# The sample setup of a hybrid decoder step, taken out of its own stage and cut into steps inside attention's last two heads

## The chip, the cores and the metric

One NeuronCore of one Trainium2 chip runs the whole program. The metric is device time in microseconds (us): the median of three runs. The rows come from one further execution, taken with the profiler.

## The reference, cut to what matters

One layer works on 2048 prompt tokens and 8 decode samples of one new token each. The samples attend over 4096 cached positions that a page table finds.

```python
z = jnp.einsum('btd,de->bte', h, w_in)      # q latent | kv latent | rotary key | gates | pool input
q_lat = rmsnorm(z[..., OFF_Q:OFF_KV], q_norm_w); ckv = rmsnorm(z[..., OFF_KV:OFF_KR], kv_norm_w)
q = jnp.einsum('btq,qhd->bthd', q_lat, w_uq)                # q_rope = rope(q[..., NOPE:])
q_abs = jnp.einsum('bthd,khd->bthk', q_nope, w_uk)          # samples only
past_ckv = cache_ckv_l[page_table].reshape(db, -1, KV_LORA) # samples only
outs.append(wsum / cnt - u[..., lo:hi])                     # trailing means over 2, 4, 8, 16 positions
y = jnp.einsum('btgc,gcd->btgd', pooled, w_pool) + b_pool
return x + gate[:, None, :] * jnp.einsum('bte,ed->btd', mixed, w_out)   # mixed: attention | pool, gated
```

## The kernel before, in words

Four stages follow each other, each a block with its own semaphores; the next one starts when all engines have ended the last. **Front** projects the tokens and writes latents, gates and pool results to DRAM; it leaves the samples' projections z there. **Attention** runs over the 8 heads. **Setup of the samples** (the stage whose tiles are called smp_) runs next, and then **out**: 16 blocks of 128 tokens through w_out, with the attention of one sample woven into every two blocks.

A head of attention takes 40 turns, k = 0 to 39, one for each pair of a group I of 512 query columns and a block j of 128 keys (turns 0 to 3 are group 0, 4 to 11 group 1, 12 to 23 group 2, 24 to 39 group 3; the last four of a group are cut by the mask). In turn k PE forms the scores (three matmuls, lines 1258 to 1260) and then the values of turn k-2 (`mm3`, lines 108 to 110). ACT writes the exponential twice, as f32 (line 1004) and rounded (line 1005). The difference of the two is written by DVE in even turns (line 1172) and by POOL in odd ones (line 1101). The scores of turn k wait for ACT's turn k-2, the values of a turn for its difference. Every head but the last also carries the projections and maxima of the next head. Every group's result goes out through `keep_out` on ACT and `store` on SP.

The setup stage loads z, the page table, states and weights on the queues of SP and ACT (w_out in 8 chunks of 512 KB, four buffers), splits w_out into a rounded part (ACT, line 1513) and a rest (POOL line 1483, DVE line 1530), turns pages into row numbers, norms and rotates the samples' latents, sums the pool windows (line 1569), makes the queries, and multiplies the first 128 token columns by gate and reciprocal denominator. POOL's `gather` (line 1373) fetches the first sample's cache rows with indirect DMAs as soon as the row numbers are there. The out stage begins with `high(0, 0)` and `low(0, 0)`, which split the first columns, and then runs units u, eight per half block; its `turn_piece` steps transpose the gathered rows, and `keep` on ACT (even pieces) or DVE (odd pieces, line 1943) takes them out of PSUM. DVE starts its loop only when the rows `gate` and `fn_w` have landed (`tab_in`).

## Time and profile before

| what | before |
|---|---|
| median of 3 runs (range) | 1486.89 us (1486.41 to 1489.12) |
| the profiled execution: its time, its span | 1487.35 us, 1485.6 us |
| busy: PE, DVE, ACT, POOL | 90%, 48%, 48%, 29% |
| front | 0 to about 500 us |
| attention | to 1100.7 us |
| setup of the samples | 1103.2 to 1146 us |
| out | from 1146 us to the end |

Times within the span are counted from its start. PE is TensorE, PEld its weight loads, DVE VectorE, ACT ScalarE, POOL GpSimd, and SP the engine that issues most DMAs (SPq). An arrow in brackets names what ended the idle time before an instruction. PEclk is the granted TensorE clock as a share of 2.4 GHz. A row by window gives the window and its length, then busy time (and instructions) of PE, PEld, DVE, ACT and POOL, PEclk, the DMA engines' busy share and GB/s. A row by groups gives busy time and mean ns of one, then idle time before.

### The profile page before, as it was taken

To read this page: it belongs to the slowest core of one execution; us is meant where nothing else is said; L and a number is where in the kernel's file an instruction comes from. 1 tells how busy PE (TensorE), PEld (TensorE's weight loads), DVE (VectorE), ACT (ScalarE), POOL (GpSimd) and SP (SyncE) were. 2 spreads that over 40 slices of the span, in tenths; PEclk is the share of its full clock that TensorE was granted. 3 is DMA by queue.
4 is the path that set the end of the run, shared out by engine and by line. 5 is a ranking of instruction groups with operands and counts; after the bars stand their busy time and mean duration, and the time that the engine had idled before them with its cause. 6 is when DMAs were issued, how large, how long until landed. Compare 5 with 4: busy or idle time off the path is not lost. (4 is left out here: it accounts for less than half of the span.)

```text
span 1485.6 us, 23111 instructions
## 1 busy us (share of the span) xinstructions
PE 1341.1 (90%) x8141; PEld 1088.9 (73%) x8141; DVE 717.0 (48%) x1274; ACT 714.4 (48%) x1337; POOL 428.2 (29%) x416
## 2 busy tenths in 40 slices
PE   5699999999994799999999899999964999999987
PEld 1389999999993567777777677777742666666655
DVE  1622332323323776766676566666316245444443
ACT  3534444454232566666666475756753232333322
POOL 1020111101113234343434243434325333333310
PEclk9699999999996999999999999999985899999999
DMA  9541121202114000000000000000036765665620
GB/s 368 205 134 47 51 74 51 66 30 69 31 36 159 5 8 5 16 4 17 5 16 4 14 8 12 8 9 8 11 86 232 211 189 181 170 162 183 186 70 31
DMA packets 86825, 117.75 MB, mean 79 GB/s; under 512 B 17720, under 2 KB 69221, under 8 KB 84544
## 3 DMA queue, kind: packets, MB, share of 16 engines
q1 hardware_dynamic: 67704, 72.65, 17.3%
q0 software_dynamic: 3456, 25.17, 4.6%
q10 hardware_dynamic: 15568, 18.65, 3.7%
q8 instruction: 60, 0.98, 0.3%
q14 instruction: 37, 0.30, 0.1%
HBM read 90.70 MB, written 25.98 MB: 79 GB/s over the span
## 5 line engine op out<-in xcount | busy, mean ns | idle before, releaser
L1101 POOL TENSOR_TENSOR pt_lo<-pt,pt_hi 128x512 fp32r<-128x512 f32 (+2 forms) x160 | 171.3, 1070 | 259.3 <-ACT pt_hi L1005 259.0
L1004 ACT ACTIVATE pt<-att_ps_s 128x512 f32<-128x512 f32 (+1 forms) x320 | 170.3, 532 | 147.3 <-PE att_ps_s L1260 79.1
L1161 DVE TENSOR_REDUCE mx<-att_ps_p 128x1 f32<-128x512 f32 (+2 forms) x300 | 177.4, 607 | 95.7 <-PE att_ps_p L1230 76.1
L108 PE MATMUL front_ps_u<-h_hi,w_hi 128*128 128x256 f32 x768 | 220.3, 287 | 0.0
L109 PE MATMUL front_ps_u<-h_lo,w_hi 128*128 128x256 f32 x768 | 217.0, 283 | 0.0
L110 PE MATMUL front_ps_u<-h_hi,w_lo 128*128 128x256 f32 x768 | 215.5, 281 | 0.0
L1172 DVE TENSOR_TENSOR pt_lo<-pt,pt_hi 128x512 fp32r<-128x512 f32 (+1 forms) x160 | 122.0, 763 | 98.5 <-ACT pt_hi L1005 96.8
L1005 ACT ACTIVATE pt_hi<-att_ps_s 128x512 fp32r<-128x512 f32 (+1 forms) x320 | 169.4, 529 | 0.0
L110 PEld LDWEIGHTS front_ps_u<-h_hi,w_lo 128*128 128x128 f32 x768 | 145.4, 189 | 0.0
L108 PEld LDWEIGHTS front_ps_u<-h_hi,w_hi 128*128 128x128 f32 x768 | 144.5, 188 | 0.5
L109 PEld LDWEIGHTS front_ps_u<-h_lo,w_hi 128*128 128x128 f32 x768 | 144.3, 188 | 0.5
L108 PE MATMUL att_ps_o<-pt_hi,v_hi 128*128 128x512 f32 (+1 forms) x320 | 127.0, 397 | 9.7 <-DVE pt_lo L1172 8.4
L108 PE MATMUL out_ps_y<-wo_hi,mixed_hi 128*128 128x512 f32 x272 | 121.7, 448 | 12.0 <-POOL mixed_lo L1883 11.4
L1258 PE MATMUL att_ps_s<-q_hi,k_hi 97*128 97x512 f32 (+1 forms) x320 | 119.2, 372 | 4.2 <-issue 4.2
L1259 PE MATMUL att_ps_s<-q_lo,k_hi 96*128 96x512 f32 (+1 forms) x320 | 118.1, 369 | 0.0
L1260 PE MATMUL att_ps_s<-q_hi,k_lo 96*128 96x512 f32 (+1 forms) x320 | 117.7, 368 | 0.0
L109 PE MATMUL att_ps_o<-pt_lo,v_hi 128*128 128x512 f32 (+1 forms) x320 | 117.0, 366 | 0.0
L110 PE MATMUL att_ps_o<-pt_hi,v_lo 128*128 128x512 f32 (+1 forms) x320 | 117.0, 366 | 0.0
L1230 PE MATMUL att_ps_p<-k_hi,q_hi 96*128 96x512 f32 (+2 forms) x300 | 111.5, 396 | 3.4 <-DVE mx L1161 2.6
L109 PE MATMUL out_ps_y<-wo_lo,mixed_hi 128*128 128x512 f32 x272 | 109.4, 402 | 0.0
L110 PE MATMUL out_ps_y<-wo_hi,mixed_lo 128*128 128x512 f32 x272 | 109.2, 401 | 0.0
L486 POOL TENSOR_TENSOR win<-u_ext 128x256 f32<-128x256 f32 (+3 forms) x32 | 20.5, 640 | 290.6 <-ACT gate_p L404 290.5
(325 smaller groups left out, 2603.8 us busy)
## 6 DMA issues: line engine op xcount, KB each, us to landing
x_rows<-in_x_prompt_dram SPq DMA_DIRECT2D x32, 512.0 KB, 4.2
ada<-in_ada_w_dram SPq DMA_DIRECT2D x8, 1024.0 KB, 13.1
out_dram<-y ACTq DMA_DIRECT2D x16, 512.0 KB, 8.6
w_raw<-in_w_in_dram SPq DMA_DIRECT2D x8, 976.0 KB, 8.5
ada_gate<-in_ada_w_dram POOLq DMA_DIRECT2D x8, 512.0 KB, 5.3
pool_scratch<-mixed SPq DMA_DIRECT2D x32, 128.0 KB, 1.9
gate_att_scratch<-gate_a SPq DMA_DIRECT2D x16, 256.0 KB, 2.4
att_scratch<-o_cols SPq DMA_DIRECT2D x32, 128.0 KB
```

The costliest lines, as they stand in the source:

```text
L108: pe.matmul(out, lhs[0], rhs[0], start=first, stop=False)
L109: pe.matmul(out, lhs[0], rhs[1], start=False, stop=False)
L110: return pe.matmul(out, lhs[1], rhs[0], start=False, stop=last)
L1004: act.activation(pt[:, k % 2, 0:n], ps_s[:, k % 2, 0:n], ACT.Exp, scale=SCALE)
L1005: act.activation(ph[0][:, k % 4, 0:n], ps_s[:, k % 2, 0:n], ACT.Exp, scale=SCALE).then_inc(exp_done, 1)
L1101: pool.tensor_tensor(ph[1][:, k % 4, 0:n], pt[:, k % 2, 0:n], ph[0][:, k % 4, 0:n].bitcast(F32), ALU.subtract).then_inc(p_lo_ready[1], 1)
L1161: dve.tensor_reduce(mx[:, I % 2, r, c:c + 1], chunk_bank(g, n)[:, 0:width], AX.X, ALU.max).then_inc(chunk_read, 1)
L1172: dve.tensor_tensor(ph[1][:, k % 4, 0:n], pt[:, k % 2, 0:n], ph[0][:, k % 4, 0:n].bitcast(F32), ALU.subtract).then_inc(p_lo_ready[0], 1)
L1230: last = pe.matmul(chunk_bank(g, n)[:, 0:width], q[slot][0][0:QK, at:at + P], kk[slot][0][0:QK, c * 512:c * 512 + width], start=True, stop ...
L1258: pe.matmul(out, kk[slot][0][0:QK + 1, keys], q[slot][0][0:QK + 1, cols], start=True, stop=False)
L1259: pe.matmul(out, kk[slot][0][0:QK, keys], q[slot][1][0:QK, cols], start=False, stop=False)
L1260: last = pe.matmul(out, kk[slot][1][0:QK, keys], q[slot][0][0:QK, cols], start=False, stop=(j < GRP * I))
```

## The change

The setup stage is gone. Its root-mean-square of the samples is taken in the front stage. Its other work stands as steps in the loops of attention's head 6 (H-2) and head 7 (H-1), the last one: a dictionary or a comparison with k says after which turn an engine does which step. SP loads w_out in head 6 (8 chunks into 8 places, no reuse) and the other inputs at the start of head 7; DVE no longer takes part in the split of w_out, POOL subtracts all eight chunks. PE's steps (`setup(k)`) stand ahead of the scores of their turn. They use PSUM tiles of attention that the last head has free, and tiles in SBUF are moved so that the new ones fit. Reciprocals of the denominators are taken per group (`divide`); that of the last group, the two SiLUs and the pool product move into the out stage, as do the loads of `crow` and `wuv_s`, while the load of `gate` moves ahead. The first gather is issued after POOL's turn 36. The first columns are split at turns 27 and 30. The core of the diff:

```diff
         scale_x(2 + b, b)
+    act.wait_ge(zs_ready, 1)
+    act.wait_ge(x_squared, 4)
+    act.activation(junk[0:DB, 0:QL], zs[0:DB, 0:QL], ACT.Square, accum_out=s_stat[:, 0:1])
+    act.activation(junk[0:DB, OFF_KV:OFF_KR], zs[0:DB, OFF_KV:OFF_KR], ACT.Square,
+                   accum_out=s_stat[:, 1:2]).then_inc(zs_squared, 1)
+    act.wait_ge(zs_var_ready, 1)
+    act.activation(s_stat[:], s_stat[:], ACT.Sqrt).then_inc(zs_sd_ready, 1)
     peeled(act, HALF, lambda i: [body(2 * i + e, e) for e in range(2)])
...
         x_rstd(2 + b, b)
+    dve.wait_ge(zs_squared, 1)
+    dve.tensor_scalar(s_stat[:, 0:1], s_stat[:, 0:1], 1.0 / QL, EPS, ALU.mult, ALU.add)
+    dve.tensor_scalar(s_stat[:, 1:2], s_stat[:, 1:2], 1.0 / KVL, EPS, ALU.mult, ALU.add).then_inc(zs_var_ready, 1)
+    dve.wait_ge(zs_sd_ready, 1)
+    dve.reciprocal(s_stat[:], s_stat[:])
     dve.wait_ge(tab_in, 96)
...
+WO_HIGH = {(H - 2, 22 + 4 * c): c for c in range(4)}
+WO_HIGH.update({(H - 1, 4 + 4 * c): 4 + c for c in range(4)})
+WO_LOW = {(H - 2, 25 + 4 * c): c for c in range(4)}
+WO_LOW.update({(H - 1, 7 + 4 * c): 4 + c for c in range(4)})
...
+    def store_last():
+        sp.wait_ge(ot_ready, NGRP * H)
...
+        sp.dma_start(att_heads[:, H - 1:H, cols], ot[0:VD, LASTG % 2, :].unsqueeze(1)).then_inc(att_last, 16)
+        sp.dma_start(den_heads[:, H - 1:H, cols], ot[VD:VW, LASTG % 2, :].unsqueeze(1)).then_inc(att_last, 16)
...
+    def load_wo():
+        sp.wait_ge(vh_ready, H)
+        sp.wait_ge(k_done, NGRP * H)
+        for c in range(KC):
+            sp.dma_start(wo_raw[:, c, :], w_out[:, c, :]).then_inc(wo_in[c], 16)
...
+    def load_setup():
+        sp.wait_ge(pv_done, NT * (H - 1))
+        sp.wait_ge(q_lo_ready, NGRP * H)
+        sp.dma_start(page_i[:], t["page_table"]).then_inc(page_in, 16)
+        sp.dma_start(spread[:], t["c_spread"]).then_inc(page_in, 16)
+        sp.dma_start(quarter[:], t["c_quarter"]).then_inc(page_in, 16)
+        sp.dma_start(z[:], zs_d[0:DB, :]).then_inc(z_in, 16)
...
+            sp.dma_start(state[:, at:at + w - 1, :], prev[:, PREV + 1 - w:, g * P:(g + 1) * P]).then_inc(state_in, 16)
...
+        sp.dma_start(wuq_s[:], t["w_uq"].rearrange("a (c p) h d -> p (a c) (h d)", p=P)).then_inc(s_w_in, 16)
+        sp.dma_start(wuk_s[:], t["w_uk"].rearrange("a k h d -> (a k) (h d)")).then_inc(s_w_in, 16)
+        sp.dma_start(wp_s[:], t["w_pool"].rearrange("a g c d -> c (a g) d")).then_inc(s_w_in, 16)
...
+        sp.dma_start(gate[:], gate_d[DB, :].partition_broadcast(P)).then_inc(gate_in, 16)
...
+        sp.wait_ge(att_out[I % 2], 32 * (2 * (H - 1) + I // 2 + 1))
+        sp.dma_start(den[:, I, :], den_rows[:, I]).then_inc(den_in, 16)
+        sp.wait_ge(rden_ready, I + 1)
+        sp.dma_start(rden_rows[:, I], den[:, I, :]).then_inc(rden_out, 16)
+        sp.wait_ge(rden_out, 16 * (I + 1))
     def body(h, e):
...
+            if isinstance(h, int) and h == H - 2 and I == 2:
+                load_wo()
+            if isinstance(h, int) and h == H - 1:
+                if I == 0:
+                    load_setup()
+                if I == 2:
+                    sp.wait_ge(s_lat_ready, 1)
+                    sp.dma_start(o[5].rearrange("a b s k -> (a b s) k"), s_lat[:, OFF_KV:OFF_KR]).then_inc(out_done, 16)
...
+                store_last()
+            else:
+                store(h, I)
+            if isinstance(h, int) and h == H - 1 and I < LASTG:
+                divide(I)
+                if I == 0:
+                    load_cols(sp, first_raw, first_gate, first_rec, slice(0, P), out_r_in0)
     load_weights(0)
     sp.dma_start(kr[:], kr_out).then_inc(kr_in, 16)
     for c in range(NGRP):
...
+    sp.wait_ge(gate_in, 16)
 @block.scalar
 def _(act):
...
+    def wo_high(c):
+        act.wait_ge(wo_in[c], 16)
+        act.activation(wo[0][:, c, :], wo_raw[:, c, :], ACT.Copy).then_inc(wo_hi_ready, 1)
+    def first_high():
+        act.wait_ge(out_gated, 1)
+        act.activation(first_hi[:], first_raw[:], ACT.Copy).then_inc(out_hi_ready, 1)
...
             exponentials(h, k)
+            if isinstance(h, int) and (h, k) in WO_HIGH:
+                wo_high(WO_HIGH[h, k])
+            if isinstance(h, int) and h == H - 1 and k == 27:
+                first_high()
             if k == 1:
...
+    def wo_low(c):
+        pool.wait_ge(wo_hi_ready, c + 1)
+        pool.tensor_tensor(wo[1][:, c, :], wo_raw[:, c, :], wo[0][:, c, :].bitcast(F32), ALU.subtract).then_inc(wo_lo_ready, 1)
+    def first_gated():
+        pool.wait_ge(out_r_in0, 16 * LOADS)
+        pool.tensor_tensor(first_gate[:], first_gate[:], first_rec[:], ALU.mult).then_inc(gate_divided, 1)
+        pool.wait_ge(gate_divided, 1)
+        pool.tensor_tensor(first_raw[:, 0:NG, :], first_raw[:, 0:NG, :], first_gate[:], ALU.mult).then_inc(out_gated, 1)
+    def first_low():
+        pool.wait_ge(out_hi_ready, 1)
+        pool.tensor_tensor(first_lo[:], first_raw[:], first_hi[:].bitcast(F32), ALU.subtract).then_inc(out_lo_ready, 1)
...
+        pool.wait_ge(q_lo_ready, NGRP * H)
+        pool.memset(qr[:], 0.0)
...
+        pool.memset(new_col[:], MASKED).then_inc(zeroed, 1)
...
+    def first_gather():
+        pool.wait_ge(setup_dve, 9)
+        pool.wait_ge(pool_dve, 6)
+        pool.wait_ge(out_done, 64)
+        pool.wait_ge(rden_out, 16 * 3)
+        gather(pool, 0, 0)
...
+            if isinstance(h, int) and (h, k) in WO_LOW:
+                wo_low(WO_LOW[h, k])
+            if isinstance(h, int) and h == H - 1:
+                if k == 2:
+                    clear()
+                if k == 24:
+                    first_gated()
+                if k == 30:
+                    first_low()
+                if k == 36:
+                    first_gather()
             if exists(h + 1, H):
                 for what, n in side[k]:
...
+        ins.then_inc(setup_dve, 1)
+        return step[0]
+    def pages(k):
+        if k == 6:
+            dve.wait_ge(page_in, 48)
+            dve.tensor_copy(page_f[:], page_i[:]).then_inc(page_step, 1)
+        if k == 9:
+            dve.wait_ge(page_turned, 1)
+            dve.tensor_copy(page_c[:], ps_k[0:NPG, 0:DB]).then_inc(page_step, 1)
+        if k == 11:
+            dve.wait_ge(page_turned, 2)
+            dve.tensor_scalar(page_x[:], ps_k[:, DB:2 * DB], quarter[:], None, ALU.add).then_inc(page_ready, 1)
+    def divide(I):
...
+    def latents(k):
+        if k == 7:
...
+        if k == 8:
...
+            dve.wait_ge(rot_step, 2)
+            dve.scalar_tensor_tensor(out=s_lat[:, OFF_KV:OFF_KR], in0=z[:, OFF_KV:OFF_KR], scalar=s_stat[:, 1:2],
+                                     in1=qn_w[:, QL:], op0=ALU.mult, op1=ALU.mult).then_inc(s_lat_ready, 1)
+        if k == 12:
+            dve.wait_ge(setup_pe, 1)
+            dve.tensor_copy(lat_c[:], ps_q[:, 0:3 * DB].rearrange("p (c b) -> p c b", c=3))
+            kept(dve.tensor_copy(krt[:], ps_q[0:ROPE, 3 * DB:4 * DB]))
...
+        if k in (10, 12, 13, 14):
+            g = (10, 12, 13, 14).index(k)
+            at = sum((2 << i) - 1 for i in range(g))
+            if g == 0:
...
+            last = dve.tensor_reduce(wsum[:, g * P:(g + 1) * P], state[:, at:at + (2 << g) - 1, :].rearrange("b s c -> b c s"),
+                                     AX.X, ALU.add)
+            if g == NG - 1:
+                last.then_inc(pool_dve, 1)
+        if k == 15:
+            dve.wait_ge(pool_dve, 1)
+            dve.tensor_tensor(wsum[:], wsum[:], u, ALU.add).then_inc(pool_dve, 1)
...
+            for g in range(NG):
...
+                last = dve.scalar_tensor_tensor(out=wsum[:, cols], in0=wsum[:, cols], scalar=1.0 / (2 << g), in1=u[:, cols],
+                                                op0=ALU.mult, op1=ALU.subtract)
+            last.then_inc(pool_dve, 1)
+        if k == 23:
+            dve.wait_ge(pool_pe, 1)
+            dve.tensor_copy(pool_c[:], ps_p[:, 0, 0:NG * DB].rearrange("p (g b) -> p g b", g=NG)).then_inc(pool_dve, 1)
...
+        if k == 16:
+            dve.wait_ge(setup_pe, 2)
+            kept(dve.tensor_copy(qrow[:].rearrange("b h d -> b (h d)").rearrange("b (k n) -> b k n", k=2),
+                                 ps_p[0:DB, :, 0:H * QK // 2]))
+        if k == 17:
+            dve.wait_ge(setup_dve, 2)
+            dve.tensor_tensor(s_rot[:, :, 0:16], qrow[:, :, NOPE + 16:QK],
...
+            dve.wait_ge(setup_dve, 3)
+            kept(dve.tensor_tensor(qrow[:, :, NOPE:QK], qrow[:, :, NOPE:QK],
...
+            dve.wait_ge(setup_dve, 4)
+            kept(dve.tensor_tensor(qrow[:, :, NOPE:QK], qrow[:, :, NOPE:QK], s_rot[:], ALU.add))
+        if k == 20:
...
+            kept(dve.tensor_copy(wuk_t[:].rearrange("p h k -> p (h k)").rearrange("p (a n) -> p a n", a=2), ps_p[0:NOPE]))
+        if k == 24:
...
+            for g in range(GRP):
+                last = dve.tensor_copy(qr[g * ROPE:(g + 1) * ROPE, :, g, :],
...
+            kept(last)
+        if k == 29:
+            dve.wait_ge(setup_pe, 5)
+            kept(dve.tensor_copy(qabs[:], ps_q[:, 0:H * DB].rearrange("p (h b) -> p b h", h=H)))
...
                 split(h, k)
+            if isinstance(h, int) and h == H - 1:
+                pages(k)
+                latents(k)
+                windows(k)
+                sample_queries(k)
+                for I, at in enumerate((11, 19, 31)):
+                    if k == at:
+                        divide(I)
...
+    def setup(k):
+        if k == 7:
+            pe.wait_ge(m_kept, NGRP * H)
+            pe.wait_ge(page_step, 1)
+            pe.transpose(ps_k[0:NPG, 0:DB], page_f[:], ident[0:DB, 0:DB]).then_inc(page_turned, 1)
+        if k == 9:
+            pe.wait_ge(page_step, 2)
+            pe.matmul(ps_k[:, DB:2 * DB], spread[:], page_c[:], start=True, stop=True).then_inc(page_turned, 1)
+        if k == 10:
...
+            pe.wait_ge(s_lat_ready, 1)
+            for c in range(3):
+                pe.transpose(ps_q[:, c * DB:(c + 1) * DB], s_lat[:, c * P:(c + 1) * P], ident[0:DB, 0:DB])
+            pe.transpose(ps_q[0:ROPE, 3 * DB:4 * DB], s_lat[:, OFF_KR:LA], ident[0:DB, 0:DB]).then_inc(setup_pe, 1)
+        if k in (13, 14):
...
+            pe.wait_ge(s_w_in, 48)
+            pe.wait_ge(setup_dve, 1)
...
+            for c in range(QC):
+                last = pe.matmul(ps_p[0:DB, i, 0:H * QK // 2], lat_c[:, c, :],
+                                 wuq_s[:, c, i * H * QK // 2:(i + 1) * H * QK // 2], start=(c == 0), stop=(c == QC - 1))
+            if i == 1:
+                last.then_inc(setup_pe, 1)
+        if k == 18:
+            pe.wait_ge(setup_dve, 2)
+            for i in range(H):
+                last = pe.transpose(ps_p[0:NOPE, i // 4, (i % 4) * P:(i % 4 + 1) * P], wuk_s[:, i * NOPE:(i + 1) * NOPE], ident[:])
+            last.then_inc(setup_pe, 1)
+        if k == 21:
+            pe.wait_ge(pool_dve, 3)
+            pe.wait_ge(setup_dve, 6)
+            for g in range(NG):
+                last = pe.transpose(ps_p[:, 0, g * DB:(g + 1) * DB], wsum[:, g * P:(g + 1) * P], ident[0:DB, 0:DB])
+            last.then_inc(pool_pe, 1)
+        if k == 22:
+            pe.wait_ge(setup_dve, 5)
+            pe.wait_ge(page_ready, 1)
...
+                last = pe.transpose(ps_k[0:ROPE, (H + i) * DB:(H + i + 1) * DB], qrow[:, i, NOPE:QK], ident[0:DB, 0:DB])
+            last.then_inc(setup_pe, 1)
+        if k == 26:
+            pe.wait_ge(pool_dve, 4)
+            for g in range(NG):
+                last = pe.matmul(ps_p[0:DB, 0, g * P:(g + 1) * P], pool_c[:, g, :], wp_s[:, g, :], start=True, stop=True)
+            last.then_inc(pool_pe, 1)
+        if k == 27:
+            pe.wait_ge(setup_dve, 7)
+            for i in range(H):
+                last = pe.matmul(ps_q[:, i * DB:(i + 1) * DB], wuk_t[:, i, :], qn_c[:, i, :], start=True, stop=True)
+            last.then_inc(setup_pe, 1)
+        if k == 31:
+            pe.wait_ge(setup_dve, 8)
+            for n in range(DB):
...
+                last = pe.matmul(ps_q[0:H, P + n:P + n + 1], qr[0:ROPE, n, 0, :], krt[:, n:n + 1], start=False, stop=True)
+            last.then_inc(setup_pe, 1)
...
+            if isinstance(h, int) and h == H - 1:
+                setup(k)
             scores(h, e, k)
...
+    sp.dma_start(crow[:].rearrange("p b k -> p (b k)"),
+                 o[5].rearrange("a b s k -> (a b s k)").partition_broadcast(P)).then_inc(tab_in, 16)
+    sp.dma_start(wuv_s[:], t["w_uv"].rearrange("a k h d -> (a k) (h d)")).then_inc(tab_in, 16)
     sp.dma_start(fn_w[:], t["final_norm_w"].partition_broadcast(P)).then_inc(tab_in, 16)
+    sp.wait_ge(att_last, 32)
+    sp.dma_start(den[:], den_rows[:, LASTG]).then_inc(den_in, 16)
     for b in range(2):
         load_x(b, b)
+    sp.wait_ge(rden_ready, 1)
+    sp.dma_start(rden_rows[:, LASTG], den[:]).then_inc(rden_out, 16)
+    sp.wait_ge(rden_out, 16)
     peeled(sp, DB, body)
     sp.wait_ge(lo_ready, NB)
     sp.dma_start(gs, gate_d[0:DB, :]).then_inc(gs_in, 16)
...
+    act.activation(z[:, LA + OFF_GP:DIN], z[:, LA + OFF_GP:DIN], ACT.Silu).then_inc(silu_ready, 1)
     peeled(act, DB // 2, lambda i: [body(2 * i + e, e) for e in range(2)])
     squares(NB - 1, 1, P)
...
+    dve.wait_ge(silu_ready, 1)
+    dve.tensor_tensor(mixed[:, DATT:], mixed[:, DATT:], z[:, LA + OFF_GP:DIN], ALU.mult).then_inc(pool_step, 1)
+    dve.wait_ge(den_in, 16)
+    dve.reciprocal(den[:], den[:]).then_inc(rden_ready, 1)
+    dve.wait_ge(tab_in, 48)
     peeled(dve, DB // 2, lambda i: [body(2 * i + e, e) for e in range(2)])
```

## Rows read from the trace of the kernel before

**Rows 1.** Busy time by window: last head, setup stage, out stage
```profile
1044.90:1099.20 54.30, 53.65 (x267) 42.23 (x266) 13.26 (x22) 40.24 (x86) 21.57 (x21) 1.00 0.05 11
1103.20:1146.00 42.80, 15.67 (x99) 9.75 (x99) 24.76 (x46) 12.85 (x17) 16.27 (x12) 0.58 0.75 248
1146.00:1485.60 339.60, 302.65 (x1952) 222.06 (x1952) 149.71 (x217) 101.95 (x164) 99.07 (x78) 0.97 0.53 154
```

**Rows 2.** Timeline at the edges of the setup stage
```profile
1099.14 0.59 ACT L1018 ACTIVATE o_cols<-att_ps_o 65x512 f32<-65x512 f32 x1 [1.24 <-PE att_ps_o L110]
...
1100.28 0.44 SPq L955 DMA_DIRECT2D den_scratch<-o_cols  x1
...
1116.02 1.03 POOL L1373 DMA_INDIRECT cr<-in_cache_krope_dram,s_page_x  x1 [0.30 <-issue]
...
1143.18 1.96 DVE L1530 TENSOR_TENSOR wo_lo<-wo_raw,wo_hi 128x1024 fp32r<-128x1024 f32 x1 [1.32 <-ACT wo_hi L1513]
...
1146.06 0.38 SPq L1360 DMA_DIRECT2D raw_cols<-att_scratch  x1
...
1149.61 0.79 PE L108 MATMUL out_ps_y<-wo_hi,mixed_hi 128*128 128x512 f32 x1 [11.44 <-POOL mixed_lo L1883]
```

**Rows 3.** Timeline of two turns in the last head, one POOL's, one DVE's
```profile
1066.86 0.39 PE L1258 MATMUL att_ps_s<-q_hi,k_hi 97*128 97x512 f32 x1
...
1068.26 0.40 PE L1258 MATMUL att_ps_s<-q_hi,k_hi 97*128 97x512 f32 x1
...
1070.37 0.46 PE L108 MATMUL att_ps_o<-pt_hi,v_hi 128*128 128x512 f32 x1
...
1068.26 0.59 ACT L1005 ACTIVATE pt_hi<-att_ps_s 128x512 fp32r<-128x512 f32 x1
...
1070.29 0.69 DVE L1172 TENSOR_TENSOR pt_lo<-pt,pt_hi 128x512 fp32r<-128x512 f32 x1 [2.12 <-ACT pt_hi L1005]
...
1068.93 1.29 POOL L1101 TENSOR_TENSOR pt_lo<-pt,pt_hi 128x512 fp32r<-128x512 f32 x1 [1.86 <-ACT pt_hi L1005]
```

**Rows 4.** Instruction groups of the setup stage, shapes kept apart
```profile
L1483 POOL TENSOR_TENSOR wo_lo<-wo_raw,wo_hi 128x1024 fp32r<-128x1024 f32 x4 | 10.6, 2661 | 0.7 <-ACT wo_hi L1513 0.6
L1513 ACT ACTIVATE wo_hi<-wo_raw 128x1024 fp32r<-128x1024 f32 x8 | 8.2, 1051 | 17.7 <-DMA wo_raw<-in_w_out_dram 9.4 <-DVE wo_lo L1530 7.3 <-POOL wo_lo L1483 1.0
...
L1569 DVE TENSOR_REDUCE s_wsum<-state 8x128 f32<-8x1920 f32 x1 | 3.5, 3489 | 0.0
...
L1597 DVE COPY s_wuk_t<-smp_ps_t 64x1024 f32<-64x1024 f32 x1 | 1.2, 1205 | 0.0
...
L1582 DVE COPY s_q<-smp_ps_s 8x768 f32<-8x768 f32 x1 | 0.9, 936 | 0.0
...
L1577 DVE SCALAR_TENSOR_TENSOR s_wsum<-s_wsum,s_z 8x128 f32<-8x128 f32 x4 | 0.9, 274 | 0.0
...
L1573 DVE TENSOR_TENSOR s_wsum<-s_wsum,s_z 8x512 f32<-8x512 f32 x1 | 0.7, 678 | 0.0
...
L1554 DVE SCALAR_TENSOR_TENSOR s_lat<-s_z,s_stat,s_qn_w 8x256 f32<-8x256 f32 x1 | 0.5, 473 | 0.0
```

**Rows 5.** Tile cr: from issue to landing, all eight gathers
```profile
DMA to landing us min/median/max: 8.9/10.7/12.9
```

**Rows 6.** Windows of 1 us around PE's stall in the out stage
```profile
1159.00:1160.00 1.00, 0.32 (x2) 0.00 (x0) 0.00 (x0) 0.00 (x0) 0.94 (x1) 1.00 1.03 377
...
1161.00:1162.00 1.00, 0.00 (x0) 0.00 (x0) 0.00 (x0) 0.69 (x1) 0.84 (x2) 0.99 1.01 377
1162.00:1163.00 1.00, 0.17 (x1) 0.17 (x2) 0.69 (x1) 0.37 (x1) 0.69 (x2) 0.50 1.12 353
...
1168.00:1169.00 1.00, 1.00 (x4) 0.82 (x3) 0.00 (x0) 0.00 (x0) 0.00 (x0) 0.60 1.05 419
```

**Rows 7.** Timeline of POOL at the start of the out stage
```profile
1158.67 1.27 POOL L1877 TENSOR_TENSOR gate_cols<-gate_cols,rec_cols 128x512 f32<-128x512 f32 x1 [8.56 <-DMA rec_cols<-rden_scratch]
```

**Rows 8.** Chain of waits at the start of the out stage
```profile
1149.77 12.29 DMA fn_w<-in_final_norm_w_dram
```

515 lines of the change are left out of this document (183 added, 332 removed).

## The prediction

> **What bounds the kernel now.** I read the busy time by window first. The setup stage takes 42.8 us, in which PE is busy for 15.67 us at a granted clock of 0.58. PE is busy for 53.65 of the 54.3 us of the last head and for 302.65 of the 339.6 us of the out stage [rows 1]. So PE bounds what lies on either side, and the setup stage is a hole for it. The timeline gives the edges of the hole: attention's last copy ends on ACT at 1099.73, SP's last issue at 1100.72, the setup's last instruction at 1145.14, the out stage's first issue comes 0.92 later, at 1146.06, and its first matmul at 1149.61 [rows 2].
>
> Next the timeline of two turns in the last head, since that is where the steps go. Count from the start of a turn's scores. PE's next scores follow after 1.40 us, ACT is done after 1.99, POOL's difference of an odd turn ends after 3.36, and PE takes the values up after 3.51. DVE's difference, in an even turn that starts at 1068.26, ends after 2.72 [rows 3]. The reader should see two things. PE has nothing to spare, so whatever it does more makes the head longer. And the other engines run far behind it: a DVE step put after the difference of turn k ends 2.72 us plus its own length d after the scores of turn k started, while PE's step ahead of turn k+1 is due after 1.40, ahead of k+2 after 2.80, ahead of k+4 after 5.60.
>
> **The stage that goes.** The last head still ends with ACT's copy and SP's two issues. SP no longer waits for them to land. With the 0.92 us that a change of stage took, the out stage would start at 1100.72 + 0.9 = 1101.6 if the heads kept their length, against 1146.06. That is 44.4 us gained. I keep all other terms against this.
>
> **PE's own steps.** All matmuls and transposes of the setup stage come into the last head. 15.67 us at 0.58 of the clock [rows 1] are 9.1 us at the full one: +9.1. At most they cost 15.7, if their length comes from something other than the clock. ACT, DVE and POOL get that much more slack.
>
> **PE's waits for DVE.** Here I think the change loses most. With the durations of rows 4 (page copies 0.15, latent copies 0.3, estimates after the smallest of them, 0.27):
> - ahead of turn 7 PE waits for `page_f` of DVE's turn 6: 2.72 + 0.15 - 1.40 = 1.5;
> - ahead of turn 9 for `page_c`, which stands behind two products for the latents in DVE's turn 8, each under 0.47: 2.72 + 0.8 + 0.15 - 1.40 = 2.3;
> - ahead of turn 13 for the latent copies of turn 12: 2.72 + 0.3 - 1.40 = 1.6;
> - ahead of turn 18 for `qrow` of turn 16. From turn 14 on DVE does its difference, the sum over 15 rows (3.49), one addition (0.68), four products (1.10), the next difference (0.69) and the copy (0.94): 2.72 + 3.49 + 0.68 + 1.10 + 0.69 + 0.94 = 9.6, due at 5.60: 4.0;
> - ahead of turn 21 for `wuk_t` of turn 20 (1.21): 2.72 + 1.21 - 1.40 = 2.5.
>
> Together +11.9. The steps at 22, 26, 27 and 31 wait for DVE work three turns back or already waited for: nothing. If DVE is late at those places for other reasons too, values wait as well; if ACT ran ahead of the row I read, each wait shrinks. I take 3 and 16 as ends [rows 3, 4].
>
> **ACT and POOL.** A chunk of w_out costs ACT 1.05 us and POOL 2.66 (2.4 when DVE is quiet) [rows 4]. In head 6 a turn is longer, as PE also does the maxima of head 7, so most of the eight steps there are hidden; +1.0, from 0 to 4. In head 7 the one after turn 4 falls where ACT has no cover yet: +1.0. The others, the first columns' split and the gating fall within PE's waits or steps above, which cover them; without that cover each POOL one would cost 1.29 + 2.66 - 2.80 = 1.15. The gather is issued after turn 36, where PE has no more steps: two issues of 1.0 and 0.3 between [rows 2] put POOL's next difference 1.1 late: +1.1.
>
> The GPSIMD Engine Reference of the Trainium skill (Specifications) says that GpSimd shares its SBUF interfaces with VectorE and that instructions with two SBUF inputs contend. The rows of the setup stage, 2.66 us here and 1.96 for the same tile on DVE, agree with it; by that rule DVE's differences beside the eight chunks would be a little slower too.
>
> **SP's queue.** At the start of head 7 SP issues some 20 loads, each 0.4 to 0.5 us [rows 2], so 10 us, and the first store of the head is queued behind them, then the denominators of group 0, for which DVE waits at turn 11. That turn is some 12 us into the head plus the waits above: hidden, if only just. Attention's loads are few, so the queues are empty. The front's added squares and root stand where PE has long sums to do: 0.
>
> **The clock.** PE stood still from 1159.32 to 1162.83. The granted clock was still 0.99 in the microsecond from 1161, 0.50 in the next, and 0.60 in the one from 1168, so it came back at 1168.8 [rows 6]. Some 6.0 us of work ran at 1.2 instead of 2.4 GHz: 3.0 us lost. The wait of 4.0 us ahead of turn 18 is as long as that standstill: +3.0 for one such fall, from 0 to 6.
>
> **The start of the out stage.** Before, DVE began when `fn_w` landed at 1162.06 [rows 8], 16.0 us after the stage's start. POOL saw the columns' last load land at 1158.67, 12.6 us after it [rows 7], so the last 1 MB (`gate`, `fn_w`) took 3.4 us. Now 1.25 MB stand there (`crow`, `wuv_s`, `fn_w`): 4.2 us, so 16.8. The tail of the first gather, issued some 5 us before the stage starts and landing 8.9 to 12.9 later [rows 5], lies in front of it: +1. Behind it comes the last group's denominator load and its reciprocal: +1.5. DVE begins 19.3 us into the stage instead of 16.0: +3.3, from 0 to 10. PE starts 3.5 us sooner within the stage, as `mixed_lo` is ready, but it then waits longer for DVE's first piece, so that gives nothing.
>
> **The sum.** -44.4 + 9.1 + 11.9 + (1.0 + 1.0 + 1.1) + 3.0 + 3.3 = -14.0. The profiled execution took 1487.35 (its span and 1.75 around it), so 1473.35; it is 0.46 above the median, which gives 1472.9, rounded to 1473 us.
>
> **The rivals.**
> - *The steps fit as they are spread.* DVE, ACT and POOL have idle time of 41, 14 and 33 us in the last head [rows 1]. If the waits come to 3 us, the clock holds and the gather has landed: -44.4 + 9.1 + 3.0 + 1.0 + 0 = -31.3, so 1456. For it: many steps stand several turns apart. Against it: the five places above don't.
> - *The gather comes too late.* It used to have the setup stage to land in. If it shares the queues with the columns and takes twice the 12.9 us, PE stands at the first transposed piece until 20 us into the stage. Up to DVE's piece, which would else be free at 20, follow six units of 0.70 and three groups of transposes of 0.35, 5.3 us, at half rate after so long a standstill 10.5: +10 on top of 1473, so 1483.
> - *The clock stays low through the steps: slower than before.* From turn 7 to turn 27 there are 20 turns of 1.40, 28 us, and 9.1 us of steps. At half rate they cost 37 more. A turn then takes 2.8, so DVE's waits (11.9) and the single fall (3.0) go: 1473 + 37 - 14.9 = 1495. It decides once some 28 us at half rate, which lose 14, come on top of the first fall. For it: waits of 1.5 to 4 us come every three turns. Against it: PE's share there stays near 70%, and the clock held for over 2 us of standing, up to 1162 [rows 6]. The Trainium skill, in TensorE: Matmul & The Clock Gate (A second HAM failure mode), tells of a kernel whose short idle times between groups of matmuls made the clock go back and forth; by that rule some of this price would be paid.
>
> **How the numbers follow.** A run tells a change from none from about 0.2%, 3 us. My sum gets 0.45, the steps that fit 0.3, the late gather 0.12, the low clock 0.07, and 0.06 is left over. Of that I give 0.04 to faster, 0.02 to no change. Faster: 0.45 + 0.3 + 0.12 + 0.04 = 0.91; slower: 0.07; same: 0.02. The range goes from 1453 (a little below the second case, for a clean head 6 as well) to 1484, the late gather.
>
> **What would show it.** In the new profile: the last head lasting about 77 us instead of 54, with PE idle ahead of its steps at turns 7, 9, 13, 18 and 21, the longest before the eight transposes of `wuk_s`; PEclk below 1 once in that head; the out stage's first matmul some 23 us after 1101.6 and its DVE loop 19 us after the stage's start. The forecast is wrong if PE's idle time in the last head is under 5 us, if the clock falls more than twice, or if the first unit's pieces wait for the gather.

## The result and the profile after

The changed kernel takes 1491.78 us (median of 7 runs, 1489.71 to 1497.91) where the kernel before took 1486.41 on the same chip: 1.0041 of it, 95% interval 1.0023 to 1.0059. It is slower by 0.4%; 1473 was forecast. The profiled execution happened to be the longest, 1497.91, with a span of 1496.1. By windows, head 7 from its turn 1 to the last value product, and the out stage (columns as in [rows 1]):

```profile
1052.89:1148.17 95.28, 77.86 (x360) 58.10 (x358) 38.31 (x62) 44.57 (x90) 38.50 (x33) 0.82 0.21 55
1153.97:1496.10 342.13, 304.40 (x1952) 224.08 (x1952) 151.39 (x219) 103.27 (x166) 93.84 (x77) 0.95 0.50 154
```

Against [rows 1]: the hole is gone, but the head takes 95.3 us where it took about 53 and 77 were expected, and its mean granted clock is 0.82 instead of 1.00. PE is idle for 17.4 us of it. The edges, from the timelines of SP and PE, against [rows 2]:

```profile
1149.45 0.42 SPq L1080 DMA_DIRECT2D den_scratch<-o_cols  x1
...
1153.97 0.41 SPq L918 DMA_DIRECT2D raw_cols<-att_scratch  x1
...
1154.01 0.77 PE L108 MATMUL out_ps_y<-wo_hi,mixed_hi 128*128 128x512 f32 x1 [5.84 <-PEq L94]
```

From the end of SP's last issue to the first of the out stage 4.1 us pass, not 0.9. Next, PE's timeline at the five places that the prediction named, turns 7, 9, 13, 18 and 21 (in brackets the idle time ahead of the instruction, and what ended it):

```profile
1062.84 0.16 PE L1634 MATMUL att_ps_k<-ident,s_page_f 8*32 8x8 f32 x1 [2.55 <-DVE s_page_f L1419]
...
1070.03 0.27 PE L1637 MATMUL att_ps_k<-s_page_c,s_spread 32*128 32x8 f32 x1 [2.35 <-DVE s_page_c L1422]
...
1080.46 0.48 PE L1650 MATMUL att_ps_p<-s_wuq,s_lat_c 128*8 128x384 f32 x1 [1.82 <-issue]
...
1097.11 0.42 PE L1657 MATMUL att_ps_p<-ident,s_wuk 128*64 128x128 f32 x1 [5.19 <-DVE s_q L1485]
...
1108.95 0.24 PE L1663 MATMUL att_ps_p<-ident,s_wsum 8*128 8x8 f32 x1 [4.36 <-DVE s_wuk_t L1501]
```

The reader should see that the places are right and that the five sum to 16.3 us, not 11.9. Windows of 4 us show what the clock did in between (it is the third figure from the end):

```profile
1060.00:1064.00 4.00, 1.45 (x8) 0.98 (x7) 1.22 (x6) 1.95 (x5) 1.26 (x1) 1.00 0.37 99
1072.00:1076.00 4.00, 4.00 (x17) 2.94 (x17) 1.01 (x4) 0.92 (x3) 1.00 (x1) 0.50 0.01 4
1092.00:1096.00 4.00, 0.00 (x0) 0.00 (x0) 3.93 (x7) 0.79 (x2) 2.83 (x2) 0.85 0.00 0
1096.00:1100.00 4.00, 2.89 (x11) 2.46 (x12) 2.35 (x6) 0.00 (x0) 0.00 (x0) 0.50 0.00 0
1104.00:1108.00 4.00, 0.59 (x3) 0.15 (x1) 3.02 (x2) 0.95 (x2) 3.12 (x2) 1.00 0.03 9
1112.00:1116.00 4.00, 4.00 (x29) 3.37 (x28) 0.53 (x2) 0.66 (x2) 0.88 (x1) 0.50 0.00 0
1124.00:1128.00 4.00, 4.00 (x15) 3.20 (x15) 0.00 (x0) 2.37 (x4) 1.28 (x1) 0.69 0.01 4
```

Each standstill is paid twice: PE does nothing in it, and behind it PE is busy at 0.50 of the clock, doing half the work. In windows of 1 us there are six such stretches between 1064 and 1130, not one, each of 3.5 to 10 us. One can add up, window by window, PE's busy time multiplied by what the clock lacks to 1. From 1053 to 1150 that gives 15.6 us lost; for the last head of the kernel before it gives 0.0.

The sixth fall, near 1125, has no standstill ahead of it. It stands behind sixteen matmuls of eight columns, the step of turn 27; the sixteen one-column matmuls of the last step, 9 us later, left the clock at 1.00:

```profile
1122.47 1.95 PE L1680 MATMUL att_ps_q<-s_qn_c,s_wuk_t 64*128 64x8 f32 x16
...
1131.68 0.20 PE L1685 MATMUL att_ps_q<-s_lat_c,s_qabs 128*8 128x1 f32 x2
```

DVE's and POOL's timelines show why DVE was later than worked out:

```profile
1066.33 2.36 POOL L1299 TENSOR_TENSOR wo_lo<-wo_raw,wo_hi 128x1024 fp32r<-128x1024 f32 x1
...
1104.79 2.34 POOL L1299 TENSOR_TENSOR wo_lo<-wo_raw,wo_hi 128x1024 fp32r<-128x1024 f32 x1
```

```profile
1067.51 1.74 DVE L1405 TENSOR_TENSOR pt_lo<-pt,pt_hi 128x512 fp32r<-128x512 f32 x1 [4.34 <-ACT pt_hi L1186]
...
1104.98 2.69 DVE L1405 TENSOR_TENSOR pt_lo<-pt,pt_hi 128x512 fp32r<-128x512 f32 x1 [1.98 <-ACT pt_hi L1186]
```

DVE's difference, else 0.69, ends at 1069.25 and 1107.67: 0.56 and 0.54 after POOL's chunk beside it has ended (1068.69, 1107.13). The two overlapped by 1.18 and 2.15 us, and the end came the same time after POOL's in both: DVE isn't slowed by a share, most of its work seems to be done when POOL is through. The sum over 15 rows, which has one input, takes 3.62 beside such a chunk, 3.61 in the same place without it (e4 below) and 3.49 before [rows 4].

Last, the chain of waits at the start of the out stage, against [rows 7, 8]:

```profile
1158.05 4.23 SPq L1875
...
1162.32 7.75 DMA last_den<-den_scratch
...
1171.06 8.17 DMA rden_scratch<-last_den
1179.24 0.02 issue
1179.26 0.39 SPq L918
...
1181.47 10.54 DMA rec_cols<-rden_scratch
```

`last_den`, the last group's denominators, is issued behind `fn_w` and lands 16.1 us into the stage; DVE stands until then and PE stands 7.9 us for its first piece. The columns of block 2 wait for the reciprocals' store: issued at 1179.26, 25 us into the stage.

### The profile page after: what moved, and what is told of

It is laid out like the page before. It is cut to its first block and busy times, and to the rows that moved or that the text cites. A ratio compares the mean times of both kernels' runs of the same rounds, so it can differ in the third digit from the quotient of the medians.

```text
span 1496.1 us, 23107 instructions
## 1 busy us (share of the span) xinstructions
PE 1354.3 (91%) x8141; PEld 1099.7 (74%) x8141; DVE 726.4 (49%) x1273; ACT 712.1 (48%) x1336; POOL 434.9 (29%) x420
## 5 line engine op out<-in xcount | busy, mean ns | idle before, releaser
L1405 DVE TENSOR_TENSOR pt_lo<-pt,pt_hi 128x512 fp32r<-128x512 f32 (+1 forms) x160 | 136.6, 854 | 114.0 <-ACT pt_hi L1186 112.7
L1609 PE MATMUL att_ps_s<-q_hi,k_hi 97*128 97x512 f32 (+1 forms) x320 | 122.4, 383 | 4.4 <-issue 4.4
```

The costliest lines, as they stand in the source:

```text
L1405: dve.tensor_tensor(ph[1][:, k % 4, 0:n], pt[:, k % 2, 0:n], ph[0][:, k % 4, 0:n].bitcast(F32), ALU.subtract).then_inc(p_lo_ready[0], 1)
L1609: pe.matmul(out, kk[slot][0][0:QK + 1, keys], q[slot][0][0:QK + 1, cols], start=True, stop=False)
```

## The experiments

The ratios are to the kernel before, timed on the same chip in the same set; the runs e1 to e4 are one set, e5 to e8 another, e9 to e11 a third, e12 a fourth. Between runs of different sets the ratios are to be compared, not the medians. Where parts of a run are compared, I use two frames that every trace has: from the store of the third group of head 6 to that of its fourth (it holds head 6's w_out steps of turns 29 to 37), and from there to the last store (head 7). The change of stage runs from the end of SP's last issue in attention to its first in the out stage; the out stage from there to the end.

| run | median us | ratio (95%) | head 6 | head 7 | change | out |
|---|---|---|---|---|---|---|
| before | 1486.4 | 1 | 26.36 | 50.75 | (45.3) | 339.5 |
| after | 1491.8 | 1.0041 (1.0023–1.0059) | 28.67 | 93.08 | 4.10 | 342.1 |
| e1 again | 1492.8 | 1.0039 (1.0021–1.0057) | 28.67 | 93.03 | 4.27 | 343.6 |
| e2 fillers | 1483.7 | 0.9976 (0.9962–0.9991) | 28.66 | 85.36 | 4.16 | 339.4 |
| e3 gather in out | 1494.6 | 1.0050 (1.0032–1.0068) | 28.67 | 94.04 | 1.46 | 346.8 |
| e4 no low part | 1485.3 | 0.9993 (0.9974–1.0012) | 26.36 | 87.00 | 4.27 | 342.0 |
| e5 low by DVE | 1487.5 | 0.9991 (0.9974–1.0008) | 26.35 | 88.99 | 4.01 | 343.3 |
| e6 spaced | 1482.5 | 0.9954 (0.9935–0.9973) | 28.70 | 79.22 | 4.32 | 341.7 |
| e7 e5+e6+gather | 1471.5 | 0.9879 (0.9858–0.9901) | 26.35 | 77.69 | 1.47 | 341.5 |
| e8 out order | 1490.5 | 1.0020 (1.0004–1.0036) | 28.69 | 92.56 | 4.12 | 340.2 |
| e10 fixed | 1463.0 | 0.9836 (0.9814–0.9857) | 26.35 | 68.59 | 1.48 | 340.3 |
| e11 in fours | 1466.0 | 0.9851 (0.9826–0.9877) | 26.35 | 69.49 | 1.47 | 341.8 |
| e9 all | 1459.0 | 0.9800 (0.9778–0.9823) | 26.35 | 68.50 | 1.47 | 337.7 |
| e12 all, fours | 1457.8 | 0.9804 (0.9786–0.9821) | 26.36 | 65.93 | 1.55 | 336.5 |

The last four columns are in us, from one profile each, and "gather" in e7 is the first gather issued at turn 29. The frames are sharp: in the fourteen profiles head 6 is 26.36 or 28.67, give or take 0.03. The medians scatter by 2 to 3 us; the kernel before had 1487.65, 1487.67, 1488.32 and 1488.86 in the four sets of experiments.

**e1, the change again.**

> The changed kernel once more, unaltered. In its profile the store of the first group of the running head ended 4.2 us later than before at 575 us, long before the moved steps, and head 6 was 2.3 us longer. If those 4.2 us are the price of the added squares and root in the front, a second profile shows them again (span about 1494 to 1496). If they are what one execution differs from the next by, it shows them at 0 to 2 and a span near 1490. In both cases the median stays 1.003 to 1.006 of the kernel before, and the granted clock falls five to seven times in the last head.

The span is 1491.0, and the store that starts at 579.2 us in the first profile starts at 574.0 (before: 575.0); in the other runs it starts anywhere from 575.6 to 579.1. So 4 us is what executions differ by. No cost of the squares in the front can be seen, though there is only one profile of the kernel before, and a cost under some 2 us would hide in this scatter. Head 6 and head 7 repeat to 0.05 us, and so do PE's five waits; the six falls come again, and the sum of lost clock is 15.6 us again.

**e2, fillers in the waits.** One of five places:

```
 def busy(n, out):
     for _ in range(n):
         pe.matmul(out, kk[1][0][0:QK, 0:P], q[1][0][0:QK, 0:256], start=True, stop=True)
 if k == 18:
+    busy(36, ps_q[:, 256:512])
     pe.wait_ge(setup_dve, 2)
```

> 126 more matmuls of 128x256, whose results nobody reads, are put ahead of the waits of turns 7 (20), 9 (20), 13 (14), 18 (36) and 21 (36) of the last head; at 2.4 GHz they take 0.107 us each, 13.5 us together, inside waits that took 16.3. Theory 1, the clock: of the 42.2 us by which the last head grew, 16.3 are waits, 9.1 the steps at full speed and the remaining 16.8 are work done at half rate after each wait. With PE never standing the clock stays near 1.00, the last head takes 78 to 82 us instead of 95, and the kernel comes out 13 to 17 us faster than the change: 1475 to 1479 where the change is at 1492, faster than the kernel before by 8 to 12. Theory 2, the steps themselves: their transposes and small matmuls are as long at full clock as at half, so the rest of 16.8 is in them and in DVE's lateness; then the last head keeps its 95 us give or take 3 and the kernel is within 3 us of the change, or slower by up to 13 where the fillers do not fit into the waits.

```profile
1068.00:1072.00 4.00, 4.00 (x14) 2.89 (x14) 0.41 (x2) 1.53 (x4) 0.99 (x1) 0.50 0.01 4
...
1088.00:1092.00 4.00, 3.30 (x28) 3.10 (x26) 3.96 (x7) 0.00 (x0) 1.98 (x2) 1.00 0.00 0
1092.00:1096.00 4.00, 3.75 (x21) 3.22 (x22) 2.32 (x7) 1.63 (x4) 0.00 (x0) 1.00 0.00 0
...
1120.00:1124.00 4.00, 4.00 (x31) 3.14 (x30) 4.00 (x3) 1.08 (x2) 2.64 (x2) 0.79 0.02 4
```

Work that nobody reads made the kernel 9 us faster than the change and 0.24% faster than before. Four of the five waits are as long as they were, within 0.1 us, if fillers and idle time are added (at turn 18 4.3 us of fillers and 0.95 idle, against 5.19). That of turn 9 is 3.96 instead of 2.35: PE came to it at full speed and had to wait for DVE all the same. The clock holds at 1.00 from 1076 to 1121. Two falls are left: one behind turn 9, where 1.57 us of the wait came uncovered, and one near 1122, this time behind the one-column matmuls. Theory 1 holds, with half the size: 7.7 us of head 7 instead of 13 to 17. The sum of lost clock fell from 15.6 to 5.1 us, and 1.6 us of the 10.5 went into the longer wait of turn 9: half rate had hidden that much of it. The steps' own length can be read here, nearly all at full clock, their spans added: 0.2 + 0.4 + 0.5 + 2.9 + 1.1 + 0.4 + 0.6 + 1.0 + 2.0 + 2.0 = 11.1 us.

**e3, the gather in the out stage.** `gather(pool, 0, 0)` moves from turn 36 to the first line of POOL's out stage.

> The first gather is issued at the head of the out stage by POOL instead of after turn 36 of the last head; all else as in the change. Theory 1: attention's block cannot close before the gather has landed, which makes the 4.1 us between SP's last issue and the first of the out stage; with the gather gone from there it takes 0.9 to 1.3 again (3 us gained), and POOL's difference of turn 37 is 1 us earlier; but the first piece of the cache then waits for a gather that lands 9 to 13 us after the issue, so PE stands 5 to 9 us more in the first unit: in all 0 to 8 us slower than the change. Theory 2: the 4.1 us are the turnover of a stage that now allocates and releases more; they stay, and the kernel is slower by the whole 5 to 9.

```profile
1147.69 0.42 SPq L1080 DMA_DIRECT2D den_scratch<-o_cols  x1
1149.57 0.41 SPq L918 DMA_DIRECT2D raw_cols<-att_scratch  x1
```

```profile
1163.43 0.47 PE L2142 MATMUL out_ps_c<-ident,cr 128*128 128x128 f32 x1 [11.32 <-DMA cr<-in_cache_krope_dram,s_page_x]
```

The change of stage falls from 4.2 to 1.5 us, so the rest of it was the gather landing. The out stage grows by 3.3 to 4.7, and head 7 is 1.0 longer, with a seventh fall of the clock. The kernel is 2 us slower than e1, within theory 1's 0 to 8. PE's stall of 11.3 us is 3.4 more than the change's 7.9, where I had expected 5 to 9 more: the change's stall for the denominators covered the rest.

**e4, the low part of w_out left out.** `wo_low` is not called, and PE multiplies by `wo[0]` twice.

> POOL's eight differences for the low part of w_out are left out, and the out stage multiplies by the high part twice, so as many matmuls run; ACT's eight copies stay. Theory 1: GpSimd and VectorE slow each other down where both run two-input operations (DVE's difference of a turn took 1.7 to 2.8 us beside such a chunk instead of 0.69), and these late differences are part of what PE waits for: then head 6 gets back its 2.3 us, DVE's difference returns to a mean of 0.77 us, the waits of turns 18 and 21 shrink by 1 us each or more and with them a clock fall; 5 to 9 us faster than the change. Theory 2: the chunks are hidden behind PE and its own waits are made by DVE's long sums alone: 0 to 2 us faster.

PE's waits at turns 9, 18 and 21, of its timeline:

```profile
1060.75 0.37 PE L1635 MATMUL att_ps_k<-s_page_c,s_spread 32*128 32x8 f32 x1 [1.24 <-DVE s_page_c L1420]
...
1086.54 0.42 PE L1655 MATMUL att_ps_p<-ident,s_wuk 128*64 128x128 f32 x1 [4.51 <-DVE s_q L1483]
...
1096.42 0.26 PE L1661 MATMUL att_ps_p<-ident,s_wsum 8*128 8x8 f32 x2 [2.36 <-DVE s_wuk_t L1499]
```

Head 6 gets back exactly its 2.31 us and head 7 6.08; the kernel is 7.5 us faster than the change. Of the 6.08 4.1 are shorter waits, and the sum of lost clock is 2.1 smaller (13.5). The five waits are 2.56, 1.24, 1.46, 4.51 and 2.36, 12.1 together: the prediction's sum was 11.9. Three of them are near their terms (1.46, 4.51 and 2.36 for 1.6, 4.0 and 2.5). The first two, forecast at 1.5 and 2.3, are 1.1 too long and 1.1 too short and cancel by luck. What the sum lacked was POOL's hold on DVE.

**e5, the low part by DVE**, in sixteen halves behind DVE's even turns.

```
-pool.tensor_tensor(wo[1][:, c, :], wo_raw[:, c, :], wo[0][:, c, :].bitcast(F32), ALU.subtract)
+dve.tensor_tensor(wo[1][:, c, half], wo_raw[:, c, half], wo[0][:, c, half].bitcast(F32), ALU.subtract)
```

> The low part of w_out is taken by DVE, in sixteen halves of 128x512 behind its own difference of an even turn, instead of by POOL in eight differences of 128x1024; nothing else is changed. Theory 1: what cost time in the run without the low part is that DVE's difference cannot run beside a two-input operation of POOL (2.80 us beside POOL's 2.35, ending 0.56 after it). A DVE half takes about 0.69 and fits between its own difference and POOL's: head 6 is 26.4 us between the stores of its last two groups again instead of 28.7, and most of the 7.5 us of the run without the low part come back: 4 to 7 us faster than the change. Theory 2: it is the work itself, whoever does it, that crowds the queue in front of PE's steps; DVE then is later still at turns 9, 18 and 21 (0.7 each), and the kernel is 0 to 3 us slower than the change.

Head 6 is at 26.35 again with the whole work done: it was the overlap, not the amount. In head 7 4.1 of 6.1 us come back. Here POOL was held up:

```profile
1082.86 4.43 POOL L1294 TENSOR_TENSOR pt_lo<-pt,pt_hi 128x512 fp32r<-128x512 f32 x1 [2.70 <-ACT pt_hi L1186]
```

instead of 1.28, and PE's values stood 2.99 us for it. It began beside DVE's sum over 15 rows, beside which the change's took 1.28, and ended behind a half (1085.50 to 1086.17) that was queued behind that sum. That the hold goes both ways fits this, but what kept POOL from 1082.86 to 1085.50 isn't shown. The ratios give 7.1 us over e1 and the medians 5.3; theory 1 said 4 to 7.

**e6, the steps spaced.** An excerpt; all steps move likewise, each three turns or more behind what it needs:

```
-if k in (10, 12, 13, 14):            # DVE's sums, the last one 3.5 us long
+for g, c0, c1 in {10: [(3, 0, 64)], 12: [(2, 0, P), (0, 0, P)], 14: [(1, 0, P)], 16: [(3, 64, P)]}.get(k, []):
-if k == 18:                          # PE: transposes of w_uk
+if k == 12:
-if k in (13, 14):                    # PE: queries
+if k in (17, 18):
```

> The steps are put three turns or more behind what they need, in DVE's even turns: page copies 6 and 10 with PE 9 and 13; latents 6 and 8 with PE 11; the transposes of w_uk go first (PE 12, copy 14), then the queries (PE 17, 18, copy 18, rotation 20, PE 24, copies 26, PE 29), the sum over 15 rows in two halves (10, 16), the pooled rest 22 to 34, the last step PE 33. The same instructions but for one sum more; w_uk's copy has a place of its own. POOL's chunks and the gather stay. Theory 1: PE's five waits (16.5 us) shrink to 1 to 5 and with them the clock's falls, of which the one at the one-column matmuls of the last step stays: head 7 from 93 us between the stores that frame it to 63 to 72, the kernel 20 to 28 us faster than the change, 1464 to 1472. Theory 2: POOL and DVE are in each other's way wherever the steps stand, and the waits come back at the values: head 7 at 75 to 85, 8 to 18 us faster.

None of the five waits is left above 0.5 us and the clock is 1.00 up to 1100, though PE's values stood 0.91 and 1.50 us for held DVE differences. But head 7 takes 79.2 and the ratios give 12.6 us over e1. Both numbers lie in theory 2's ranges and not in theory 1's, while most of the loss is neither theory's: a stall of 4.88 us, at a place where there was none, with some 10 us of work at half rate behind it. In front of it DVE stood 5.77 us for denominators. The stall is e7's too:

**e7, spaced, low part by DVE, gather at turn 29.** An excerpt, against e6; the wait added is a helper's, written out here:

```
 if k == 28:
+    pool.wait_ge(p_lo_ready[0], NT // 2 * (H - 1) + k // 2 + 1)
     first_gated()
-if k == 36:
+if k == 29:
     first_gather()      # its tiles now lie over the state and s_wuq
```

> The spaced steps, with DVE taking the low part of w_out in halves, the first columns' gating and low part of POOL put behind DVE's difference at turns 28 and 32, and the gather issued at turn 29, 7 turns earlier (its tiles lie over the state and the query weights, which are done by then). If POOL and DVE holding each other up is what the spaced steps leave, and the 4.1 us at the change of stage are the gather still landing: head 6 gets 2.3 us back, head 7 takes 62 to 67 us, the change of stage 0.9 to 1.3 us; 6 to 12 us faster than the spaced steps alone, 26 to 38 faster than the change. If the low part crowds DVE instead: within 3 us of the spaced steps alone. If the change of stage stays at 4, it was not the gather.

The change of stage takes 1.5 us with the gather done, head 6 26.35. The kernel is 11 us faster than e6, within the 6 to 12 expected, but head 7 misses its range by 10 us and the gain over the change is 24 us by the ratios, not 26 to 38. DVE's timeline, then SP's:

```profile
1087.56 0.69 DVE L1408 TENSOR_TENSOR pt_lo<-pt,pt_hi 128x512 fp32r<-128x512 f32 x1 [1.25 <-ACT pt_hi L1190]
1096.30 0.94 DVE L1437 RECIPROCAL s_den<-s_den 32x128 f32<-32x128 f32 x1 [8.05 <-DMA s_den<-den_scratch]
```

```profile
1081.20 0.70 SPq L1122 DMA_DIRECT2D rden_scratch<-s_den  x1
1083.06 0.41 SPq L920 DMA_DIRECT2D raw_cols<-att_scratch  x1
...
1086.07 2.40 SPq L1077 DMA_DIRECT2D att_scratch<-o_cols  x1
...
1094.26 0.73 SPq L1120 DMA_DIRECT2D s_den<-den_scratch  x1
```

I had put the first group's reciprocal at turn 18 and the second's at 24. SP waits for the first before it stores the second group, whose denominators so landed at 1096, and DVE stood 8.05 us in front of them with its difference queued behind. A mistake of my schedule, of the very kind that the change makes: a wait in a queue that other work stands behind.

**e10, the reciprocals at turns 18, 30, 34** instead of 18, 24, 32. Nothing else differs from e7.

> The spaced version with DVE's low part and the early gather, and only the reciprocals of the second and third group of denominators moved, from DVE's turns 24 and 32 to 30 and 34. There PE stood 6.75 us before the values that need DVE's difference of turn 24, while DVE did nothing: by the order of its queue it was waiting for the second group's denominators, which SP had stored late. If that is so, the stall and the half-rate stretch behind it (12 us at 0.50, 6 us lost) go: 10 to 13 us faster than with the reciprocals at 24 and 32, 0.979 to 0.982 of the kernel before. If the stall was DVE and the gating of POOL at turn 28, it stays, moved by a few turns: within 2 us.

Head 7: 77.69 to 68.59. The median falls by 8.5 us, the ratio by 0.0043, 6.4 us, less than the 10 expected, but the stall is gone and the clock is 1.00 for the 56 us up to 1100, with all of PE's steps in them. The sum of lost clock is 3.3 us. A wait of DVE at turn 34, for the third group's denominators, remained, as the next run shows.

**e11, the last step in fours.**

```
-if k == 33:
+if k in (33, 34, 35, 36):
     pe.wait_ge(setup_dve, 8)
-    for n in range(DB):
+    for n in range(2 * (k - 33), 2 * (k - 33) + 2):
```

> As the run beside it, but the last step's sixteen one-column matmuls (2.05 us, in one piece ahead of turn 33) come in fours ahead of turns 33 to 36. In every run the granted clock was 0.6 to 0.8 in the 4 to 8 us behind this step although PE never stood there. Theory 1: two microseconds of one-column matmuls count for the clock as standing does; in fours (0.5 us each) they don't, the clock stays at 1.00 and 1.5 to 2.5 us are saved. Theory 2: the fall there belongs to something else (the late halves of other waits, the stores): the same time within 1 us.

The windows behind the start of the step in e10, where its sixteen one-column matmuls run from 1098.9 to 1100.9:

```profile
1096.00:1100.00 4.00, 4.00 (x31) 2.95 (x32) 3.19 (x4) 2.95 (x6) 3.42 (x3) 1.00 0.56 147
1100.00:1104.00 4.00, 4.00 (x26) 3.13 (x25) 1.62 (x3) 1.09 (x2) 2.90 (x2) 0.74 0.97 405
1104.00:1108.00 4.00, 4.00 (x17) 3.04 (x16) 1.47 (x4) 2.50 (x5) 1.37 (x2) 0.83 0.43 148
```

and in e11:

```profile
1100.00:1104.00 4.00, 4.00 (x28) 2.75 (x26) 2.64 (x3) 2.01 (x5) 2.77 (x2) 1.00 0.93 393
1104.00:1108.00 4.00, 3.63 (x26) 2.21 (x25) 2.31 (x2) 1.62 (x4) 2.75 (x3) 1.00 0.54 212
...
1112.00:1116.00 4.00, 2.46 (x8) 2.20 (x9) 3.12 (x8) 0.80 (x3) 0.00 (x0) 0.63 0.01 4
```

The fall behind the step is gone, as theory 1 said. But the expectation has a reading wrong: the fall does not stand behind this step in every run. In the change, e1, e4, e5 and e8 the sixteen one-column matmuls in one piece left the clock at 1.00, and the fall stood behind the eight-column matmuls, some 7 us earlier. In e2, e6, e7, e9 and e10 it stood behind the one-column ones, in e3 behind both. So six of eleven profiles show it behind the step in one piece, and neither of the two with fours (this one and e12). That the fours remove it is likely, not shown. The time is not better: DVE stood 4.44 us at turn 34 for the third group's denominators (3.30 in e10), PE then 2.74 (2.18), and the clock fell there.

**e8, the out stage's loads in another order** (the change otherwise). `last_den`, x and `fn_w` are issued ahead of the reciprocals' store, `crow` and `w_uv`; DVE waits for the tables where it uses them.

> Only the out stage's loads are put in another order: the last denominators and x ahead of fn_w, then the reciprocals' store, crow and w_uv last, and DVE waits for fn_w and crow where it uses them instead of at its start. Theory 1: DVE's first piece comes when last_den lands, some 8 us into the stage instead of 17, so PE's stall of 8.0 us in the first unit goes: 5 to 8 us faster than the change. Theory 2: PE then waits for the gather or for the columns of block 2 instead: 0 to 3 us faster.

PE's stall fell from 8.0 to 2.8 us as theory 1 has it; the out stage is 3.3 us shorter than e1's, the time 2 to 3 us, which is what theory 2 gave, and the interval overlaps with the change's. ACT stood 6.0 us for block 2's columns.

**e9, all moves**, with block 2's columns ahead of `fn_w`.

> As the first of these runs, and the out stage's loads in the new order, with the columns of block 2 loaded ahead of fn_w too, so that they don't wait for the last reciprocals. In the run with the order alone PE's stall of 8.0 us before the first piece fell to 2.8, but block 2's columns landed at 1182.2, and ACT, queued behind them, held PE up 2.6 us. If that was what ate the gain, this version is 4 to 7 us faster than the first of these runs. If the first 17 us of the stage are bound by what the DMA engines move, whatever the order, 0 to 2 us.

4.1 us faster than e10 by the median, 0.0036 or 5.4 us by the ratio; the out stage is 337.7 against 340.3. That is in the range expected, 4 to 7, but the intervals just overlap, so it is likely, not shown.

**e12, e9 with the fours, and the third reciprocal at turn 38.** SP's wait for that reciprocal's store moves behind the last group's stores.

> The version with all moves (spaced, low part by DVE, early gather, out stage's order), with the last step in fours, and with DVE's reciprocal of the third group put from turn 34 to 38, SP's wait for its store behind the last group's store. In both runs before, DVE stood 3.3 and 4.4 us at turn 34 until that group's denominators had landed, its differences of turns 36 and 38 came late and PE stood 2.2 and 2.7 us; the run in fours had a granted clock of 1.00 up to that stall and 0.50 to 0.66 behind it. If that wait is what took the gain of the fours, the last head now keeps 1.00 to its end, its 68.6 us between the framing stores become 63 to 66, and the kernel is 3 to 6 us faster than the version with all moves, 0.976 to 0.978 of the kernel before. If the fours themselves cost what they save, or the out stage takes it back (its first pieces wait for transfers), it is within 2 us of it.

Head 7 is 65.93, in the range, and PE's waits in it sum to 1.2 us. But the medians differ from e9's by 1.2 us and the ratios not at all, where 3 to 6 were expected: not settled whether e12 is better than e9. One clock fall is back, at another step, behind sixteen matmuls of eight columns that end at 1094.7:

```profile
1092.00:1096.00 4.00, 4.00 (x25) 3.35 (x24) 3.03 (x5) 1.45 (x3) 3.09 (x3) 0.95 0.09 25
1096.00:1100.00 4.00, 4.00 (x16) 2.66 (x15) 0.77 (x2) 2.75 (x5) 3.76 (x3) 0.62 0.01 2
```

The same step left the clock at 1.00 in e2, e9, e10 and e11. Either version is 2% faster than the kernel before and 2.3 to 2.4% faster than the change.

## Why the prediction was wrong

Most of its account was right; the clock's part was not, and half of the error of 20.0 us is there. Term by term, measured from the profile of the change against that of before; the clock's is what is left of head 7's growth, 93.08 - 50.75 = 42.3:

| term | predicted | measured |
|---|---|---|
| stage gone | -44.4 | -41.2 (45.3 to 4.1) |
| PE's steps | +9.1 | +11.1 (e2) |
| PE's waits | +11.9 | +16.3 |
| head 6 | +1.0 | +2.3 |
| clock, with ACT's chunk and the gather's issue | +3.0 + 2.1 | 42.3 - 16.3 - 11.1 = +14.9 |
| out stage | +3.3 | +2.6 |
| sum | -14.0 | +6.0 |

The sum is that of the frames and so holds by construction; the first profile's other 4.5 us lie ahead of head 6's frame. What it can be held against is the second profile (1485.6 + 6.0 = 1491.6, measured 1491.0) and the medians (+5.4). The clock's +14.9 is a remainder, and the sum of lost clock, read from the windows, gives 15.6 for it in both profiles.

- **The clock.** This is the step that failed: "+3.0 for one such fall, from 0 to 6". Five waits and one step of small matmuls made six falls, each with 3.5 to 10 us at half rate; they cost 14.9 us (15.6 read directly) where 3.0 was put. The prediction took the standstill of [rows 6] as the measure, and counted only the one wait that was as long. The waits of turns 7, 9 and 13, of 2.55, 2.35 and 1.82 us, had a fall behind them too. e2 shows the cause by holding the clock: 7.7 us of head 7 come back although no wait is shorter. The rule of the Trainium skill cited in the prediction (TensorE: Matmul & The Clock Gate, A second HAM failure mode), that short idle times between groups of matmuls make the clock go back and forth, spoke for this; the trace agrees with it, with a fall in or behind each of the five waits.
- **The rival "the clock stays low"** came out on the right side, and close (1495 for 1492), with 0.07. Its mechanism was half right, and the closeness is luck: it let DVE's waits vanish at half rate and lost 37 us in a row. In fact the waits stayed at 16.3, and 15 us were lost, in pieces: the clock came back each time before the next wait.
- **PE's waits.** The formula was right in the main: without POOL's chunks it gives 11.9 and e4 shows 12.1, though two of its five terms were off by 1.1 us in opposite directions. The error, 4.2 us against e4, is POOL's hold on DVE, of w_out's chunks on its differences and on the sums of turn 15 (the addition took 1.34 us beside a chunk, 0.68 in e4). The sentence about the shared interfaces stood in the prediction, and "a little slower" was its price; the row showed 2.69 for 0.69. The page Trainium Architecture — The Big Picture of the Trainium skill (What this means for kernel authors) says that VectorE and GpSimd contend for a shared pair of SBUF ports, as an exclusive lock and not a bandwidth split. The trace agrees, with DVE ending 0.54 to 0.56 after POOL each time.
- **Head 6** was costed as mostly hidden behind PE's longer turn, +1.0. All of its 2.31 is POOL's hold on DVE (e4, e5).
- **PE's steps** came to 11.1 for 9.1 at full clock; scaling the setup stage's busy time by its mean clock gave too little, and why isn't shown.
- **The change of stage** was taken at 0.9 by the row of another stage. It waited for the gather: issued at turn 36, from 1142.95 on, with 8.3 us to landing, it had some 3 us to go when SP issued its last store (e3, e7).
- **The out stage** came out close, +2.6 for +3.3 (+4.1 in e1), but partly by luck: the term was DVE's later beginning, forecast as 3.3 us later and measured as 1.0 (17.0 us into the stage, 19.3 forecast), and block 2's columns, which waited for the reciprocals' store, were not in it. With both moved, e9's out stage is 2.6 us shorter than e10's. That SP's queue is hidden held, and no cost of the front can be seen.
- **The rival of the late gather** (1483, at 0.12) played no part: in the change no piece waited for the gather; moved to the out stage (e3) it cost what the change of stage gave back.
- **The rival "the steps fit as they are spread"**, 1456 at 0.3, was wrong of this change but near to what can be had: e9 and e12 come to 1458 to 1459, with the steps put as far behind their inputs as the prediction's own reckoning asks, DVE taking w_out's low part, an earlier gather and another order of the out stage's loads.

What stays open: why the eight-column matmuls drop the clock in seven profiles and the one-column ones in six, and each leaves it at 1.00 in others; what kept POOL in e5; and whether e12 beats e9.

## What to carry to other kernels

Putting dependent steps into a stage that is bound by PE costs each wait twice, as standing and as half-rate work behind it; so put a step as many turns behind its input as the slower engines lag, and count the places where PE stands, not only the microseconds. Before giving POOL a two-input operation because it is idle, see whether DVE has one to run then: the row to read is the longest instance of DVE's commonest instruction, not its mean. A wait delays all that is issued behind it in its queue, on SP as on DVE, so ask of a moved wait what lands when.

## What the runs showed of the hardware

- A DVE operation with two inputs in SBUF that started beside a two-input operation of POOL ended 0.54 to 0.56 us after it: 0.69 became 1.74 and 2.69, and 2.80 in e1. A reduction of one input was not held (3.62 beside a chunk, 3.61 without). POOL was held once as well (1.28 became 4.43, in e5).
- PE's clock can fall with no idle time ahead, behind some 2 us of matmuls with few columns: behind sixteen of one column in six of eleven profiles (e10: 0.74 and 0.83 in the next 8 us), behind sixteen of eight columns in seven of eleven where it stood at 1.00 (e12: 0.62). In fours between full turns the one-column ones left it at 1.00 in both profiles.
- A wait of 2.35 us grew to 3.96 when PE no longer ran at half rate ahead of it (e2): part of what a clock fall costs is hidden by the next wait.
- 126 matmuls for nothing made a kernel 0.6% faster (9 us).
- This change of stage takes 1.5 us with no gather under way, and 4.0 to 4.3 when a 2.5 MB gather was issued 5 to 7 us before.
